# Moving the second half of a gather behind the seventh expert, and parking six results

## The edit

The first eight experts (FIRST = 8) are written out instead of four. The gather's second half and the spreading of the slot weights stand behind the seventh gate/up and the sixth down product. The results of experts 1 to 7 are copied by ScalarE to buffers of their own and turned later: 1 to 4 behind the slot weights, 5 and 6 behind the eighth gate/up. The windows of experts up to the eighth are read by `near`; a flag for the crowded case (a second pass over all experts) also takes in the start of the eighth expert. The fourth down load is issued ahead of the fifth pair. The hidden values are turned behind a whole gate/up instead of in its middle, for all experts. In the last four experts VectorE makes the third pair matrix and the hidden values of the last expert ahead of the scaling of expert 30.

```diff
             load_pair(0)
-            for e in range(1, 5):
+            for e in range(1, 4):
                 load_pair(e)
                 load_down(e - 1)
+            load_down(3)
+            load_pair(4)
...
@@ ScalarE
-            for n in range(1, 4):
+            for n in range(1, FIRST):
                 hidden_out(main, n)
                 gate_sigmoid(main, n + 1, bank[n % 2])
                 if n == 2:
+                    act.wait_ge(ct_set, 1)
+                if n == 6:
                     for j in range(KD, 2 * KD):
                         gathered(j)
                     weights_out()
-                    act.wait_ge(main["yt"], 1)
-                result_out(main, n)
+                    act.wait_ge(main["yt"], 3)
+                result_out(main, n, parked[n])
...
@@ VectorE
+                for n in range(1, FIRST + 1):
+                    if n == FIRST:
+                        put_parked(5)
+                        put_parked(6)
+                    hidden(main, n, bank[(n - 1) % 2])
+                    if n == 7:
                         dve.wait_ge(starts_set, 1)
                         dve.wait_ge(ga_out, 16)
...
+                    if n == 7:
                         dve.wait_ge(weight_set, 2)
+                        dve.wait_ge(main["yt"], 2)
+                        for m in range(1, 5):
+                            put_parked(m)
...
+                    if pairs_too and j == 2:
+                        pairs(j)
+                        continue
+                    if pairs_too and j == 3:
+                        held_back = place(first)
+                        put(main, first + 1, bank[5], held_back)
...
@@ TensorE
-                    if k == KD // 2 and halfway:
-                        halfway()
...
+                for e in range(1, FIRST + 1):
+                    i = U_EXPERT + 3 * (e - 1)
+                    pe.wait_ge(main["xg"], e)
+                    weights(i)
+                    weights(i + 1)
+                    gate_up(main, slot_of(i), xg[:, (e - 1) % 2, :], bank[(e - 1) % 2])
+                    if e == 1:
+                        continue
+                    turn_hidden(main, e - 1)
+                    if e == FIRST:
+                        for n in (5, 6):
+                            pe.wait_ge(main["out"], n - 4)
+                            turn_result(main, n, bank[4 + (n - 1) % 4], parked[n])
+                    if e > 2:
+                        pe.wait_ge(main["ys"], e - 2)
+                    weights(i - 1)
+                    down(main, e - 1, slot_of(i - 1))
+                    if e == 7:
+                        other_half()
+                        spread_weights()
+                        for n in range(1, 5):
+                            if n == 3:
+                                pe.wait_ge(weight_set, 2)
+                            turn_result(main, n, bank[4 + (n - 1) % 4], parked[n])
...
+                    gate_up(main, slots[3 * j], xg[:, j % 2, :], bank[j % 2])
...
+                    turn_hidden(main, first + (j - 1))
+                    turn_result(main, first + (j - 2), bank[4 + j % 2])
+                    here(j - 1, 2)
+                    down(main, first + (j - 1), slots[3 * j - 1])
```

More of the change, by code:

```diff
@@ L230, in hybrid_step @@
         y_s = at(85248, [P, 512])
+        parked = {n: at(off, [P, 512]) for n, off in ((1, 74240), (2, 71680), (3, 20480), (4, 36864), (5, 85248), (6, 20480), (7, 85248))}
         yj_high = rounded("yj_high", 38912, [P, 5, D])
@@ L245, in hybrid_step @@
         ln3_side, bpg_side = (ring[:, 11, 0:512], ring[:, 11, 512:1024]), ring[:, 11, 1024:1536]
-        small = fixed("small", [P, 1340])
+        small = fixed("small", [P, 1352])
         cursor = [0]
@@ L253, in tiny @@
             cursor[0] += n
-            assert cursor[0] <= 1340, cursor[0]
+            assert cursor[0] <= 1352, cursor[0]
             if len(shape) == 2:
@@ L257, in tiny @@
             return v
-        NEAR = 4
+        NEAR = 7
+        FIRST = 8
         ORDER = (0, 2, 1)
@@ L881, in hidden_out, with result_out @@
                 nc.scalar.copy(hT[:], bank[2][:, 0:P]).then_inc(q["hT"], 1)
-            def result_out(q, n):
+            def result_out(q, n, dst=y_s):
                 act.wait_ge(q["y"], n)
-                nc.scalar.copy(y_s[:], bank[3][:, :]).then_inc(q["ys"], 1)
+                nc.scalar.copy(dst[:], bank[3][:, :]).then_inc(q["ys"], 1)
             def four_experts(first):
@@ L907, in _ @@
                     weights_out()
-                    act.wait_ge(main["yt"], 1)
-                result_out(main, n)
-            with act.Fori(0, EARLY // 4 - 1) as i:
-                four_experts(i * 4 + 5)
+                    act.wait_ge(main["yt"], 3)
+                result_out(main, n, parked[n])
+            with act.Fori(0, (EARLY - FIRST) // 4) as i:
+                four_experts(i * 4 + (FIRST + 1))
             for j in range(3, 5):
@@ L1416, in _ @@
             link(V.tensor_reduce(cnt_max[:, 0:1], bank[6][:, 160:192], AX.X, ALU.max))
+            link(V.scalar_tensor_tensor(cnt_max[:, 0:1], off[:, NEAR:NEAR + 1], WIN / (320.0 - WIN), cnt_max[:, 0:1], ALU.mult, ALU.max))
             link(V.tensor_scalar(cnt_max[:, 1:2], cnt_max[:, 0:1], float(WIN), None, ALU.is_gt))
@@ L1435, in slot_weights, with put_parked @@
                 link(V.memset(slot_weight[:, PAIRS:SORTED], 0.0))
+            def put_parked(n):
+                before = place(n - 1)
+                put(main, n, bank[4 + (n - 1) % 4], before)
             def first_experts():
-                for j in range(4):
-                    hidden(main, 1 + j, bank[j % 2])
-                    if j == 3:
+                for n in range(1, FIRST + 1):
[4 more added lines that the diff above has]
+                    if n == 7:
                         dve.wait_ge(starts_set, 1)
                         dve.wait_ge(ga_out, 16)
-                    pick(j % 2, near(j + 2) if j + 2 <= NEAR else place(j + 2), main["xg"])
-                    if j == 0:
+                    pick((n - 1) % 2, near(n + 1) if n + 1 <= NEAR else place(n + 1), main["xg"])
+                    if n == 1:
                         permutation(1)
-                    if j == 1:
+                    if n == 2:
                         slot_weights()
-                        dve.wait_ge(starts_set, 1)
+                    if n == 7:
                         dve.wait_ge(weight_set, 2)
[L1451 to L1454, removed]
+                        dve.wait_ge(main["yt"], 2)
+                        for m in range(1, 5):
+                            put_parked(m)
+                before = place(6)
+                put(main, 7, bank[4], before)
             def pairs(n):
@@ L1475, in _ @@
             first_experts()
-            with dve.Fori(0, EARLY // 4 - 1) as i:
-                four_experts(i * 4 + 5)
+            with dve.Fori(0, (EARLY - FIRST) // 4) as i:
+                four_experts(i * 4 + (FIRST + 1))
             def low_gate(n):
@@ L1998, in other_half @@
                 pe.wait_ge(pt_set, 2 * (TILES + 1))
+                pe.wait_ge(starts_set, 1)
                 for j in range(KD, 2 * KD):
-                    pe.wait_ge(ga_out, max(j - 3, 6))
-                    if j == 10:
-                        pe.wait_ge(starts_set, 1)
+                    pe.wait_ge(ga_out, max(j - 3, KD))
                     gather_all(j)
@@ L2019, in spread_places, with gate_up @@
                 last.then_inc(rank_ps, 1)
-            def gate_up(q, slot, x, b, halfway=None):
+            def gate_up(q, slot, x, b):
                 w = ring[:, slot:slot + 2, :].rearrange("p s (k n f) -> p s k f n", k=KD, f=2)
                 for k in range(KD):
-                    if k == KD // 2 and halfway:
-                        halfway()
                     for f in range(2):
@@ L2043, in down, with turn_result, first_experts, four_experts @@
                 last.then_inc(q["y"], 1)
-            def turn_result(q, n, b):
-                if isinstance(n, int) and n == 1:
-                    pe.wait_ge(ga_out, 16)
+            def turn_result(q, n, b, src=y_s):
                 pe.wait_ge(q["ys"], n)
                 for c in range(4):
-                    last = nc.tensor.transpose(b[:, P * c:P * (c + 1)], y_s[:, P * c:P * (c + 1)], ident)
+                    last = nc.tensor.transpose(b[:, P * c:P * (c + 1)], src[:, P * c:P * (c + 1)], ident)
                 last.then_inc(q["yt"], 1)
-            def four_experts(first, slots, here, behind=(2, 2, 2, 2), places_too=False):
+            def first_experts():
+                for e in range(1, FIRST + 1):
[22 more added lines that the diff above has]
+                            turn_result(main, n, bank[4 + (n - 1) % 4], parked[n])
+            def four_experts(first, slots, here, places_too=False):
                 for j in range(4):
@@ L2059, in four_experts @@
                     here(j, 1)
```

(14 more changed lines are left out.)

## The computation

```python
h = silu(x1 @ w_gate[e]) * (x1 @ w_up[e])      # (n, 256), for 32 experts e
y = y + (h * comb[:, e, None]) @ w_down[e]     # comb: the router's weight, two non-zero per token
x2 = LN2(alpha * x1 + y)
```

## The kernel as it stood

| what | before |
|---|---|
| median of 3 runs | 560.92 us |
| profiled execution, its own time | 560.71 us |
| profiled execution, span | 559.0 us |
| PE busy | 528.8 us, 95% |
| DVE busy | 287.3 us, 51% |
| ACT busy | 193.3 us, 35% |
| granted TensorE clock, mean | 0.981 |
| L2028 PE, gate/up, 1024 products | 128.6 us |
| L2041 PE, down, 256 products | 61.9 us |
| L2050 PE, turning the result, 128 products | 20.9 us |
| the three loads of an expert | 1024.0 KB each |

### One profiled run, no edit

How to read it: one execution, slowest core, us unless ns; L and a number is a source line. 1 busy time by engine, 2 the same in 40 slices (tenths; PEclk the granted TensorE clock), 3 DMA queues, 4 the chain that set the end, 5 groups by cost and what they waited for, 6 DMA issues and landing times.

```text
span 559.0 us, 9691 instructions
## 1 busy us (share of the span) xinstructions
PE 528.8 (95%) x3681; PEld 383.9 (69%) x3681; DVE 287.3 (51%) x622; ACT 193.3 (35%) x366; POOL 64.8 (12%) x91
## 2 busy tenths in 40 slices
PE   7999989999999999999999999999999899979992
PEld 7999878888899998768655454544444445446771
DVE  3543866564575796775832222222221222378877
ACT  4544654443463361353222111111111121264433
POOL 2000012321442520000000000000000000033010
PEclk9999999999999999969999999999999999989997
DMA  8998356755331970294899999999999999991101
GB/s 272 380 349 265 121 169 201 246 192 174 120 105 53 331 258 21 82 421 173 331 374 402 428 422 422 421 421 421 421 422 422 422 421 420 383 315 44 57 38 56
DMA packets 48794, 153.69 MB, mean 275 GB/s; under 512 B 3376, under 2 KB 28149, under 8 KB 36336
## 3 DMA queue, kind: packets, MB, share of 16 engines
q1 hardware_dynamic: 43778, 138.25, 64.5%
q0 software_dynamic: 3936, 12.60, 6.7%
q10 hardware_dynamic: 1046, 2.37, 1.2%
HBM read 150.43 MB, written 2.90 MB: 274 GB/s over the span
## 4 chain that ended last, share of the span: by engine, by line
PE 73%; DMA 10%; DVE 9%; ACT 2%; issue 2%; POOL 2%; SPq 1%; DVEq 1%; ACTq 0%; POOLq 0%
PE bank L1697 19%; PE bank L2028 17%; DMA ring<-in_w_up_dram 9%; PE bank L2041 7%; PE bank L1640 4%; PE bank L1891 3%; PE bank L2050 2%; PE bank L1967 2%; PE bank L1657 2%; PE bank L2132 2%; PE bank L1936 2%; PE bank L1752 1%; DMA vec<-in_lam_k_dram 1%; PE bank L2034 1%; DVE arena L1230 1%
## 5 line engine op out<-in xcount | busy, mean ns | idle before, releaser
L2028 PE MATMUL bank<-ring,arena 128*64 128x256 f32 x1024 | 128.6, 392 | 5.2 <-DMA ring<-in_w_up_dram 3.7
L2028 PEld LDWEIGHTS bank<-ring,arena 128*64 128x64 f32 x1024 | 70.3, 135 | 59.9 <-issue 24.1
L1391 DVE TENSOR_TENSOR arena<-bank,arena 128x512 f32 x32 | 22.1, 692 | 132.9 <-PE bank L2050 127.0
L1697 PE MATMUL bank<-x_high,w_high 128*128 128x320 f32 x248 | 79.4, 320 | 0.0
L1697 PE MATMUL bank<-x_low,w_high 128*128 128x320 f32 x248 | 76.6, 309 | 0.0
L1697 PE MATMUL bank<-x_high,w_low 128*128 128x320 f32 x248 | 76.5, 308 | 0.0
L2041 PE MATMUL bank<-ring,arena 128*64 128x512 f32 x256 | 61.9, 604 | 0.0
L1005 DVE TENSOR_TENSOR w_low<-ring,w_high 128x1024 fp32r<-128x1024 f32 x32 | 40.1, 1260 | 32.8 <-ACT w_high L645 32.8
L1697 PEld LDWEIGHTS bank<-x_high,w_high 128*128 128x128 f32 x248 | 46.6, 188 | 2.4 <-issue 2.3
L1697 PEld LDWEIGHTS bank<-x_low,w_high 128*128 128x128 f32 x248 | 46.7, 188 | 0.1
L1697 PEld LDWEIGHTS bank<-x_high,w_low 128*128 128x128 f32 x248 | 46.5, 188 | 0.0
(11 more groups left out here) (329 smaller groups left out, 894.0 us busy)
## 6 DMA issues: line engine op xcount, KB each, us to landing
ring<-in_w_gate_dram SPq DMA_DIRECT2D x32, 1024.0 KB, 15.6
ring<-in_w_up_dram SPq DMA_DIRECT2D x32, 1024.0 KB, 17.7
ring<-in_w_down_dram SPq DMA_DIRECT2D x32, 1024.0 KB, 18.2
ring<-in_w_in_dram SPq DMA_DIRECT2D x16, 1024.0 KB, 11.4
arena<-in_cache_k_dram POOLq DMA_DIRECT2D x16, 256.0 KB, 3.6
arena<-in_cache_v_dram POOLq DMA_DIRECT2D x16, 256.0 KB, 3.4
ring<-in_w_o_dram SPq DMA_DIRECT2D x4, 1024.0 KB, 10.6
ring<-in_w_ple_gate_dram SPq DMA_DIRECT2D x4, 1024.0 KB, 16.0
```

Of the source, the lines that this page charges most:

```text
L1391: V.tensor_tensor(YsT[:, :, bass.ds(place, WIN)].rearrange("p (d c) n -> p c d n", d=2), b[:, :].rearrange("p (c d n) -> p c d n", c=4, d= ...
L1697: last = mm(bank[j % 2][:, 0:T], w[:, j % 4, k, :], x[:, k, :], start=(k == n == 0), stop=(k == KD - 1 and n == 2))
L2028: last = mm(b[WIN * f:WIN * (f + 1), 0:256].rearrange("p (s n) -> p s n", s=2), x[:, WIN * k:WIN * (k + 1)], w[:, :, k, f, :], start=(k == ...
```

## Timing with the edit

New time over old: 0.9938, so faster.

The changed kernel takes 557.77 us (median of 20 runs, 555.89 to 560.61), the kernel before 561.12 us in the same 20 rounds; the ratio is 0.9938 (95% interval 0.9924 to 0.9953), which is 3.5 us less. Forecast were 558.4 us and 2.6 us less.

A forecast was written before the change was run, and what follows sets the result against it. The expert stage is bound first by TensorE, later by the weight stream; 2.2 us from the stream and some 0.4 us from VectorE's order at the end sum to 2.6 us less, 558.4 us, range 557.2 to 560.2 us.

The forecast's parts named there:

- the stream is the limit: Expert stage, 22nd to 28th expert: gate/ups wait about 0.75 us for weights, experts follow at 7.46 us instead of 6.49 us.
- The sum for the stream: Weight loads in the expert stage: 2.5 + 2.0 - 2.3 = 2.2 us gained.
- the load carried early: Fourth down load, moved into idle queue time ahead of the first gate/up's end: 2.5 us less to carry afterwards.
- old leaks: Load queue idle at 290 to 295 us (1.6 us) and 300 to 305 us (0.45 us): 2.0 us together, to go.
- new leak: Load queue idle before the eighth gate/up ends, 52 us after the first, against 49.8 us of loads: some 2.3 us.
- an early expert: Early experts on TensorE: 3.7 us gate/up, 1.9 us down and 0.8 us exposed turn, given as 6.35 us each.
- TensorE's work per expert stays as it is: Expert stage: TensorE's own work taken as 6.49 us per expert, with no gain summed for a shorter gate/up.
- narrowly: Expert stage: TensorE alone would allow about 3.5 us, the stream gains 2.2 us, so the stream stays the limit.
- VectorE's new order at the end: Last experts: hidden values formed ahead of a pair matrix and a scaling, freeing some 0.4 us of a 0.76 us wait.
- a late eighth gate/up: Early experts or pause costing TensorE over 2.6 us more than summed idle the queue; 4 us gives 562.3 us; slower 0.06.
- The exposed turns: Early experts: turning the hidden values, with nothing over ScalarE's copy of 0.27 us, takes 0.8 us each.

## Afterwards

### Why the prediction was right, and where it was not

The main cause of the measured gain of 3.5 us is that the stream of weights stands idle less between the first gate/up and the 28th, which waits for it. In the traces that stretch went from 186.34 to 183.44 us, 2.9 of the 4.2 us that they show from the first gate/up to VectorE's last scaling. The idle time of the stream's queue, with the 2.5 us of the fourth down load that was still to be carried before, fell from 4.7 to 1.9 us. The other 1.3 us lie in the last experts, where the stream no longer counts: 1.1 us from a shorter gate/up, 0.2 us from VectorE's order at the end.

**That the stream is the limit, and that its idle time is what counts: right.** After the change gate/ups still wait for their weights, from the 23rd to the 28th, at 7.46 us apiece. In eight kernels (before, after, and six with one or two of three parts of the change: the gather moved, the hidden values turned behind the gate/up, the fourth down load ahead) the stretch was 181.4 to 182.1 us plus the idle time of the queue, plus 2.5 us where the fourth down load was still to be carried.

**The sum for the stream, 2.5 us for the load carried early, 2.0 us of old leaks gone, 2.3 us of new leak, 2.2 us less in all: right in its mechanism, its last term too large.** A leak is time in which the queue of loads stands idle. The new one, behind the gather's pause after the seventh gate/up, measures 1.3 + 0.45 = 1.75 us. (The prediction's own figures, 52 us less 49.8 us of loads, give 2.2 us and not 2.3.) The eighth gate/up ended 51.2 us behind the first and not 52 us: an early expert took 6.27 us and not 6.35 us, and the gather's pause 9.67 us where the figures of the prediction leave 10.2 us for it. With the measured leak the sum is 2.75 us, and 2.9 us were measured.

**Read as prices of single parts, the sum is wrong, and the experiments show how.** The fourth down load issued early, alone on the kernel before, saved nothing (ratio 1.001, 0.9988 to 1.0032): the queue ran dry 2.5 us sooner at the next pause, and its leak grew from 1.6 to 4.2 us. In the changed kernel putting the load back costs 0.93 us in the stretch and not 2.5 us, because it fills the leak there. The move of the gather is worth the most in that stretch, 1.7 us alone (timed 0.9953, 0.9929 to 0.9977) and 1.9 us on top of the rest; in that last comparison the times, 0.9949 and 0.9938, do not tell the two kernels apart. Its pause is no shorter (9.64 us before, 9.67 us after, from the start of the gather to the next gate/up); it comes when seven pairs and six down loads have been let go, 20 loads and 49.8 us of work for the queue, where three pairs and three down loads, 9 loads and 22 us, had been let go before the fourth gate/up ended.

**That TensorE's work per expert stays as it is: missed, and the largest error.** The prediction took 3.7 us for a whole gate/up in the early experts and gave nothing for it in the others. Turning the hidden values behind the gate/up instead of in its middle takes an expert from 6.49 to 6.27 us. In the stretch that waits for weights this is only waited away, but from the 28th gate/up to the turning of results behind the 32nd it is 1.1 us: 35.04 us with the turn in the middle, 33.91 us with it behind, and the same in every variant to 0.2 us. Alone it made the kernel faster by 0.45% (0.15 to 0.75%). It also keeps the ninth gate/up early: with the turn back in the middle from the ninth expert on the ninth ended 0.9 us later and the stream's stretch was 0.65 us longer. For the same reason the stream was not the limit "narrowly": the prediction allowed TensorE alone 3.5 us, but after a gain of 2.9 us it still waited 5.3 us in all for the 23rd to the 28th expert.

**That VectorE's new order at the end frees 0.4 us: too large.** The wait of 0.76 us for the last hidden values did go, but TensorE then waited 0.42 us for ScalarE's copy of the 31st result. From the turning of the 30th result to the last scaling it is 7.87 us before and 7.70 us after, and pairs of kernels that differ in the order and in one other part put it at 0.1 to 0.2 us.

**The way in which it could have ended slower, a late eighth gate/up:** it did not come. The exposed turns cost 0.45 us of waiting each, and the last copy of the gathered blocks another 0.52 us, and the eighth gate/up still ended 0.8 us sooner than summed.

In the traces 4.2 us were gained where 2.6 us had been summed: 0.7 us more in the stream's stretch, 1.1 us that were missed, 0.2 us less at the end. The times show 3.5 us, known to 0.8 us either way. So they confirm the size of the whole but not these terms. That the measured time lies inside the forecast range owes something to luck: a term of 1.1 us was missing from the sum, and a gain of 4.2 us, as the single traces show it, would have given 556.7 us, below the range of 557.2 to 560.2 us.

### What to carry to other kernels

Where a stream of loads is the limit further on, count its idle time from the first load that waits for a slot to the last consumer that waits for data; a load brought forward is worth only what of it no later pause idles away. Put a long pause of the consumer where it has already let go enough loads to cover it: here the gather took 6.13 us in both places, and TensorE was away from the gate/ups for 9.64 and 9.67 us. And do not break up a run of products of one shape with a single product of another, if the next group of that other shape can take it in.

### What the runs showed of the hardware

A 128x128 turn put into the middle of the 64-column products of a gate/up costs more than next to the other 128x128 turns: an expert takes 6.49 us in the first form and 6.27 us in the second, with the same products. In the first form the shape changes four times per expert, in the second twice, which makes about 0.11 us for a change of shape (an estimate from the difference, 0.22 us over two changes). That the change of shape is the cause is argued from this count; no run changes the shapes and leaves the order. TensorE shows as busy throughout in both. The Trainium skill, "TensorEngine Tiling (Array Packing)", Key Properties, says that a change of the tiling mode drains the engine. The traces agree in that fewer changes took less time; they do not show the drain itself.

The stream of 1 MB loads holds 420 to 424 GB/s in every 20 us from 340 to 440 us in all eight kernels, with the turn in the middle of the gate/up and behind it. The Trainium skill, "DMA: Bandwidth & Descriptors", Specifications, gives two limits, 435 GB/s for the fabric and about 358 GB/s for one core's share of the memory; the measured rate is above the second and near the first, for a kernel that runs alone.
